# Waits for the semaphores of long landed loads move from the program's end to ahead of the last three stores

## The chip, the cores and the metric

The kernel runs on one Trainium2 chip, on 8 cores at once. Each core computes its own share and no core sends anything to another. The time is the device time in microseconds (us) of the slowest core. A core's profile tells, for each engine (TensorE as PE and PEld, VectorE as DVE, ScalarE as ACT, GpSimd as POOL, SyncE as SP), when each instruction began and how long it took. An engine's name with a q behind it (SPq, POOLq) means instructions that the engine's sequencer handles by itself: waits, DMA issues, drains.

## The reference, cut to what matters

One layer of a hybrid decoder is computed on 8 prompt sequences (2048 rows of width 1024) and 128 short sample sequences (4 rows each). Each core has one prompt sequence and 16 sample sequences (64 rows).

```python
h = rms_norm(x, g_norm) * (1 + scale) + shift          # scale, shift, gate from silu(c) @ w_ada + b_ada
p = h @ w_in                                           # (B, T, 3584), split in seven parts of 512
y_a = b_a * dwconv3(c_a * h_a) * silu(z_a)             # width 512
y_b = u_b * (tril(W_s) layer_norm(v_b) + b_s) * silu(z_b)
y = concatenate([y_a, y_b], -1) @ w_out
out = rms_norm(x + gate * y, g_final)
```

The outputs are the normed rows of prompt and samples, the last rows of the convolution's input, and the normed `v` rows of the samples.

## The kernel before, in words

The 16 prompt tiles (128 rows each) and the one sample tile of a core are worked off in five blocks (`BLOCKS`: 4, 4, 3 with the samples, 3, and 2 tiles). In each block `A1`, `A2`, `V` and `GB` make the projections and the gated product `yT`. The output projection of a block's tiles runs inside the next block: `C_mm` (matmuls), `C_s1` (gate and residual on DVE, line 736 to 739), `C_sq` and `C_s2` (the statistic of the final norm: ACT, DVE line 807, POOL line 809), `C_s3` (DVE line 818, then the store to `y_p`). The last block's two tiles, 0 and 1, end the program. Tile 1 is done in halves: `C_mm_half` twice, `C_end1` twice, then `C_end2` with two half stores.

The order of the work is written out by hand: each call of `op` appends an instruction to the stream of one engine, and each engine works its stream off in order. `Sched` finds from the tiles that each operation reads and writes which earlier ones it must wait for. Loads of weights and of the first activations are issued by POOL (46 DMAs on 40 semaphores, taken in rotation, `ndma`); later loads, transposes and every store are issued by SP (on 8 semaphores, in rotation). ACT issues none.

`Sched.emit` writes the program out. Its inner function `run` goes through one engine's stream; for each operation it collects in `need` one entry for each semaphore, with the largest value wanted (line 121 to 124), and emits one wait for each entry (line 128) that the engine has not waited for already (`seen`). A dict keeps the place of a key that was first put in, so a later and larger value takes the place of the first one.

At the end of SP's stream stands a `nop` that reads all output names (line 1137), so that SP waits for the 8 semaphores of its stores. Behind it, SP waits once more for the last value of each semaphore of each queue (line 158 to 164). It does this without regard to `seen`: 8 semaphores of SP and 40 of POOL. Then the block of streams ends: each engine drains, POOL collects the engines and sends them on (line 138).

The last stores in SP's stream, in order: tile 2 of the block before (`C_s3`), tile 0 of the last block (`C_s3(B, 0)`), and the two halves of its tile 1 (`C_end2`).

Of the kernel before, what the change touches and what calls it, by code (L numbers as in the profile page):

```python
# [17 lines left out]
BLOCKS = ((4, False), (4, False), (3, True), (3, False), (2, False))  # L18

class Op:  # L20
    __slots__ = ("eng", "fn", "deps", "is_dma", "needed", "sem", "val", "prev")

    def __init__(self, eng, fn, is_dma):
        self.eng = eng
        self.fn = fn
        self.is_dma = is_dma
        self.needed = False
        self.deps = []
        self.sem = None
        self.val = 0  # L30
        self.prev = None

class Sched:
    COMPUTE = ("pe", "act", "dve", "pool")
# [55 lines left out]
    def emit(self):  # L90
        nc = self.nc
        sems = {e: nc.alloc_semaphore(name=f"sem_{e}") for e in self.COMPUTE}
        dsems = {q: [nc.alloc_semaphore(name=f"dsem_{q}_{i}") for i in range(self.ndma[q])]
                 for q in self.QUEUES}
        for e in self.ALL:
            c = 0
            dmas = []
            for o in self.streams[e]:
                if o.is_dma:
                    n = self.ndma[e]  # L100
                    di = len(dmas)
                    o.sem = dsems[e][di % n]
                    o.val = 16 * (di // n + 1)
                    o.prev = dmas[di - n] if di >= n else None
                    dmas.append(o)
                elif o.needed:
                    c += 1
                    o.sem = sems[e]
                    o.val = c
        streams = self.streams  # L110
        stats = {}

        def run(e, eng):
            seen = {}
            nw = 0
            for o in streams[e]:
                need = {}
                waits = list(o.deps)
                if o.is_dma and o.prev is not None:
                    waits.append(o.prev)  # L120
                for d in waits:
                    key = d.sem.num
                    if key not in need or need[key][1] < d.val:
                        need[key] = (d.sem, d.val)
                for key, (sem, val) in need.items():
                    if seen.get(key, 0) >= val:
                        continue
                    eng.wait_ge(sem, val)
                    seen[key] = val
                    nw += 1  # L130
                ins = o.fn(eng)
                if o.is_dma:
                    ins.then_inc(o.sem, 16)
                elif o.needed:
                    ins.then_inc(o.sem, 1)
            stats[e] = (len(streams[e]), nw)

        with nc.Block() as block:
            @block.tensor
            def _(eng):  # L140
                run("pe", eng)

            @block.scalar
            def _(eng):
                run("act", eng)

            @block.vector
            def _(eng):
                run("dve", eng)

            @block.gpsimd
            def _(eng):
                run("pool", eng)

            @block.sync
            def _(eng):
                run("sp", eng)
                for q in self.QUEUES:
                    last = {}
                    for o in streams[q]:  # L160
                        if o.is_dma:
                            last[o.sem.num] = (o.sem, o.val)
                    for sem, val in last.values():
                        eng.wait_ge(sem, val)
        return stats

class Alloc:
# [23 lines left out]
def build_nc(limit=None):  # L191
# [36 lines left out]
    def op(eng, fn, r=(), w=(), dma=False):  # L228
        return S.op(eng, fn, reads=r, writes=w, dma=dma)
# [68 lines left out]
    def nxt(key, n):  # L298
        i = cnt[key] % n
        cnt[key] += 1  # L300
        return i
# [8 lines left out]
    def nstat():  # L310
        i = nxt("stat", 16)
        return stat[:, 16 * i:16 * i + 16], ("stat", i)
# [6 lines left out]
    def store(dst, src, r, name):  # L319
        op("sp", lambda e: e.dma_start(out=dst, in_=src), r=r, w=[name], dma=True)  # L320
        out_res.append(name)
# [388 lines left out]
    def C_mm(B, i, k0, k1):  # L710
        ti, P, kind = B.tiles[i]
        R = slice(64, 128) if kind == "s" else slice(0, 128)
        if k0 == 0:
            cst[(B.i, i)] += [nbank(), nbank()]
        b0, b1 = cst[(B.i, i)][1:3]

        def fn(pe):
            for k in range(k0, k1):
                for n, bk in ((0, b0), (1, b1)):
                    ii = pe.matmul(bk.t[R, :], lhsT=yT[B.y][:, k, ti * 128:ti * 128 + P], rhs=wout_bf[:, n, k, :],  # L720
                                   start=(k == 0), stop=(k == 7))
            return ii
        op("pe", fn, r=[("yT", B.y, k) for k in range(k0, k1)] + [("wout", 0), ("wout", 1)], w=[b0.res, b1.res])

    def C_s1(B, i, sq=True):
        ti, P, kind = B.tiles[i]
        R = slice(64, 128) if kind == "s" else slice(0, 128)
        (xt, xr), b0, b1 = cst[(B.i, i)]
        g = gate_s if kind == "s" else gate_p
        gr = [("gate_" + kind, n) for n in range(2)] + [("gate_h", n) for n in range(2)]  # L730
        ro = nxt("o", NOB)
        o, ores = ob[ro], ("o", ro)
        st, sres = nstat()

        def fn(e):
            e.tensor_tensor(out=o[R, 0:512], in0=b0.t[R, :], in1=g[R, 0:512], op=ALU.mult)  # L736
            return e.tensor_tensor(out=o[R, 512:1024], in0=b1.t[R, :], in1=g[R, 512:1024], op=ALU.mult)  # L737
        op("dve", fn, r=[b0.res, b1.res] + gr, w=[ores])
        op("dve", lambda e: e.tensor_tensor(out=o[R, :], in0=o[R, :], in1=xt[R, :], op=ALU.add),  # L739
           r=[ores, xr], w=[ores])  # L740
        cst[(B.i, i)] = (o, ores, st, sres)
        if sq:
            C_sq(B, i)
# [8 lines left out]
    def C_mm_half(B, i, n):  # L752
        ti, P, kind = B.tiles[i]
        bk = nbank()
        cst[(B.i, i)].append(bk)

        def fn(pe):
            for k in range(8):
                ii = pe.matmul(bk.t[:, :], lhsT=yT[B.y][:, k, ti * 128:ti * 128 + P], rhs=wout_bf[:, n, k, :],
                               start=(k == 0), stop=(k == 7))  # L760
            return ii
        op("pe", fn, r=[("yT", B.y, k) for k in range(8)] + [("wout", n)], w=[bk.res])

    def C_end1(B, i, n):
        if n == 0:
            ro = nxt("o", NOB)
            cend[i] = (ro,) + nstat()
            for h in range(2):
                S.alias(("oh", h), [("o", ro)])
        ro, st, sres = cend[i]  # L770
        (xt, xr), bk = cst[(B.i, i)][0], cst[(B.i, i)][1 + n]
        gr = [("gate_p", n), ("gate_h", n)]
        o = ob[ro]
        sl = slice(512 * n, 512 * n + 512)
        op("dve", lambda e: e.tensor_tensor(out=o[:, sl], in0=bk.t[:, :], in1=gate_p[:, sl], op=ALU.mult),
           r=[bk.res] + gr, w=[("oh", n)])
        op("dve", lambda e: e.tensor_tensor(out=o[:, sl], in0=o[:, sl], in1=xt[:, sl], op=ALU.add),
           r=[("oh", n), xr], w=[("oh", n)])
        op("act", lambda e: e.activation(out=junk[:, sl], in_=o[:, sl], func=AF.Square, scale=D ** -0.5,
                                         accum_out=st[:, 2 + n:3 + n]),  # L780
           r=[("oh", n)], w=[("ss", n), "junk"])
# [30 lines left out]
    def C_s3(B, i):  # L812
        ti, P, kind = B.tiles[i]
        R = slice(64, 128) if kind == "s" else slice(0, 128)
        o, ores, st, sres = cst[(B.i, i)]
        rs = st[R, 1:2]
        dst = y_s[0:64, :] if kind == "s" else y_p[(B.t0 + ti) * 128:(B.t0 + ti + 1) * 128, :]
        op("dve", lambda e: e.scalar_tensor_tensor(out=o[R, :], in0=o[R, :], scalar=rs, in1=gf_bc[R, :],  # L818
                                                   op0=ALU.mult, op1=ALU.mult),
           r=[ores, sres, "gf_bc"], w=[ores])  # L820
        store(dst, o[R, :], [ores], ("out_y", B.i, i))
# [178 lines left out]
    for b in range(nb):  # L1000
# [124 lines left out]
        if last:  # L1125
            C_mm(B, 0, 0, 7)
            C_mm(B, 0, 7, 8)
            C_s1(B, 0)
            C_mm_half(B, 1, 0)
            C_end1(B, 1, 0)  # L1130
            C_s2(B, 0)
            C_mm_half(B, 1, 1)
            C_end1(B, 1, 1)
            C_s3(B, 0)
            C_end2(B, 1)

# [59 lines left out]
```

## Time and profile before

| what | us |
|---|---|
| median of 3 runs | 337.69 |
| lowest and highest of them | 336.74 and 387.06 |
| span of the profiled execution, slowest core (3) | 337.4 |
| span of its fastest core (6) | 332.9 |
| PE busy in it | 289.6 (86%) |
| DVE busy in it | 191.1 (57%) |
| ACT, POOL busy in it | 114.4 (34%), 111.5 (33%) |

The page gives the profiled execution's span as its own time; there is no other figure for that execution. The span is from the first to the last instruction of a core. Waits, drains, DMA issues and other instructions of the sequencers are not counted as busy. A wait's row starts when the wait is satisfied.

### The profile page before, as it was taken

What the parts mean: (1) busy time and instruction counts of PE and PEld (TensorE: products, weight loads), DVE (VectorE), ACT (ScalarE), POOL (GpSimd) and SP (SyncE); (2) the same over time, 40 slices, a digit from 0 to 9 for tenths busy, and PEclk for the clock granted to TensorE, in tenths of its full rate; (3) what the DMA queues carried; (4) which work ended last, traced back from release to release, by engine and by line L of the source; (5) the groups of instructions that cost most, each with busy time, mean ns of one, the idle gap of its engine ahead of it and who ended that gap; (6) DMA issues with size and microseconds to landing.
All of it is one profiled execution on the core that took longest, in us unless ns stands there. A gap on an engine that the chain in (4) does not pass through costs nothing.

```text
span 337.4 us, 5521 instructions; the slowest of 8 cores (332.9 to 337.4 us)
## 1 busy us (share of the span) xinstructions
PE 289.6 (86%) x1723; PEld 148.2 (44%) x1723; DVE 191.1 (57%) x355; ACT 114.4 (34%) x207; POOL 111.5 (33%) x164
## 2 busy tenths in 40 slices
PE   0345739999999999999999999999999999998840
PEld 0222314444444444444455454446555558764420
DVE  0351015445573554287878839478746657476881
ACT  2511014207452234313543156524224523321330
POOL 7493055213523531042326342313322131241210
PEclk9999958999999999999999999999999999999995
DMA  6999999999998984349335725115560012346223
GB/s 160 210 157 173 162 164 151 160 190 255 208 207 151 174 158 82 100 82 315 121 96 153 191 90 158 54 62 80 172 187 2 31 64 69 119 99 184 99 87 126
DMA packets 22992, 46.47 MB, mean 138 GB/s; under 512 B 10930, under 2 KB 11314, under 8 KB 21940
## 3 DMA queue, kind: packets, MB, share of 16 engines
q0 software_dynamic: 6624, 21.24, 35.5%
q1 hardware_dynamic: 16340, 24.89, 26.0%
q8 instruction: 14, 0.23, 0.3%
q14 instruction: 14, 0.11, 0.1%
HBM read 50.76 MB, written 8.85 MB: 177 GB/s over the span
## 4 chain that ended last, share of the span: by engine, by line
PE 59%; DMA 25%; DVE 5%; issue 4%; POOL 3%; DVEq 1%; ACT 1%; SPq 1%; POOLq 0%; ACTq 0%
PE pb L489 36%; PE pb L720 14%; DMA win_bf<-win_l 12%; DMA wada<-wada_l 10%; PE pb L608 7%; DMA xa<-x_s 2%; DVE ob L818 1%; PE pb L672 1%; POOL xa L317 1%; DMA hT<-xn 1%; DVE ob L736 1%; DVE ob L737 1%; DVE tmp L682 0%; PE pb L415 0%; POOL wh L355 0%
## 5 line engine op out<-in xcount | busy, mean ns | idle before, releaser
L489 PE MATMUL pb<-hT,win_bf 128*128 128x512 bf16 (+3 forms) x680 | 126.0, 342 | 1.6 <-DMA win_bf<-win_l 1.3
L489 PEld LDWEIGHTS pb<-hT,win_bf 128*128 128x128 bf16 x680 | 66.0, 98 | 57.9 <-issue 2.8
L720 PE MATMUL pb<-wout_bf,yT 128*128 128x512 bf16 (+1 forms) x256 | 58.1, 379 | 2.8 <-DVE tmp L663 1.3
L489 PE MATMUL pb<-hT,wh 128*128 128x512 bf16 (+3 forms) x280 | 55.9, 363 | 2.8 <-DVE hT L435 2.8
L565 POOL TENSOR_TENSOR yT<-tmp,tmp 128x512 bf16<-128x512 f32 (+3 forms) x20 | 23.3, 1164 | 61.4 <-DVE tmp L560 32.3
L489 PEld LDWEIGHTS pb<-hT,wh 128*128 128x128 bf16 x280 | 28.2, 101 | 29.3 <-issue 9.8
L546 DVE SCALAR_TENSOR_TENSOR tmp<-spad,pv,tmp 128x512 f32<-128x512 f32 (+2 forms) x40 | 27.0, 674 | 21.0 <-ACT tmp L537 13.8
L692 POOL TENSOR_TENSOR yT<-tmp,tmp 128x512 bf16<-128x512 f32 (+3 forms) x20 | 22.0, 1099 | 49.8 <-DVE tmp L682 24.7
L720 PEld LDWEIGHTS pb<-wout_bf,yT 128*128 128x128 bf16 (+1 forms) x256 | 23.9, 98 | 30.6 <-issue 3.7
L749 ACT ACTIVATE junk<-ob 128x1024 bf16<-128x1024 f32 (+1 forms) x16 | 16.9, 1053 | 40.3 <-DVE ob L739 40.3
L608 PE MATMUL pb<-wv_bf,hT 128*128 128x512 bf16 (+1 forms) x136 | 30.3, 379 | 0.0
L392 DVE TENSOR_SCALAR xn<-xa,stat 128x1024 bf16<-128x1024 f32 (+1 forms) x17 | 13.7, 806 | 26.7 <-POOL stat L385 26.7
L431 ACT ACTIVATE hT<-hT,shT,aT 128x384 bf16<-128x384 bf16 (+2 forms) x28 | 18.0, 696 | 25.6 <-DVE aT L480 22.6
L537 ACT ACTIVATE tmp<-spad,pv 128x512 f32<-128x512 f32 (+2 forms) x20 | 12.7, 636 | 39.4 <-DVE spad L526 28.9
L526 DVE TENSOR_TENSOR spad<-pb,tmp 128x512 f32<-128x512 f32 (+2 forms) x20 | 11.7, 584 | 22.6 <-PE pb L489 11.0
L660 ACT ACTIVATE tmp<-pb 128x512 f32<-128x512 f32 (+3 forms) x20 | 10.3, 513 | 35.5 <-PE pb L489 35.5
L739 DVE TENSOR_TENSOR ob<-ob,xc 128x1024 f32<-128x1024 f32 (+1 forms) x15 | 18.4, 1225 | 6.8 <-DMA xc<-x_p 4.5
L381 ACT ACTIVATE junk<-xa 128x1024 bf16<-128x1024 f32 (+1 forms) x17 | 17.9, 1054 | 12.5 <-DMA xa<-x_p 11.9
L809 POOL TENSOR_TENSOR stat<-stat,mhalf 128x1 f32<-128x1 f32 x16 | 9.5, 596 | 37.2 <-DVE stat L807 24.5
L818 DVE SCALAR_TENSOR_TENSOR ob<-ob,stat,gf_bc 128x1024 f32<-128x1024 f32 (+1 forms) x16 | 20.5, 1279 | 1.5 <-POOL stat L809 1.4
L638 ACT ACTIVATE vn_bf<-pb,stat 128x512 bf16<-128x512 f32 x16 | 11.3, 774 | 27.6 <-DVE stat L632 16.4
L608 PEld LDWEIGHTS pb<-wv_bf,hT 128*128 128x128 bf16 (+1 forms) x136 | 13.3, 99 | 15.8 <-issue 0.4
(96 smaller groups left out, 255.0 us busy)
## 6 DMA issues: line engine op xcount, KB each, us to landing
y_p<-ob SPq DMA_DIRECT2D x15, 512.0 KB, 2.8
xc<-x_p SPq DMA_DIRECT2D x14, 512.0 KB, 6.5
wada<-wada_l POOLq DMA_DIRECT2D x6, 1024.0 KB, 34.7
xa<-x_p POOLq DMA_DIRECT2D x10, 512.0 KB, 38.4
win_bf<-win_l POOLq DMA_DIRECT2D x17, 256.0 KB, 41.7
xa<-x_p SPq DMA_DIRECT2D x8, 512.0 KB, 6.6
wout_bf<-wout_l POOLq DMA_DIRECT2D x2, 1024.0 KB, 59.4
wh<-winh_l POOLq DMA_DIRECT2D x4, 256.0 KB, 26.6
```

What stands on the lines that cost most here:

```text
L381: op("act", lambda e: e.activation(out=junk[0:P, :], in_=xa[ra][0:P, :], func=AF.Square, accum_out=ss), r=[("xa", ra)], w=[sres, "junk"])
L392: op("dve", lambda e: e.tensor_scalar(out=xn[rn][0:P, :], in0=xa[ra][0:P, :], scalar1=rs, scalar2=None, op0=ALU.mult), r=[("xa", ra), sres ...
L431: op("act", lambda e, k=k: e.activation(out=hb[:, k, 0:B.NP], in_=hb[:, k, 0:B.NP], func=AF.Identity, scale=aT[:, k, 0:1], bias=shT[:, k, ...
L489: ii = pe.matmul(bk.t[:, 0:B.N], lhsT=wsl(m, k), rhs=hT[B.h][:, k, 0:B.N], start=(k == 0), stop=(k == 7))
L546: ii = e.scalar_tensor_tensor(out=o[:, 0:NP], in0=spad[j][:, tp:tp + NP], scalar=cw(j, tp), in1=a[:, 0:NP], op0=ALU.mult, op1=ALU.add)
L565: op("pool", lambda e: e.tensor_tensor(out=yT[B.y][:, j, 0:N], in0=c2[:, 0:N], in1=sg[:, 0:N], op=ALU.mult), r=[c2r, sgr], w=[("yT", B.y, j)])
L608: ii = pe.matmul(bk.t[0:P, :], lhsT=hT[B.h][:, k, ti * 128:ti * 128 + P], rhs=wv_bf[:, k, :], start=(k == 0), stop=(k == 7))
L692: op("pool", lambda e: e.tensor_tensor(out=yT[B.y][:, 4 + j, 0:N], in0=tU[:, 0:N], in1=mb[:, 0:N], op=ALU.mult), r=[tUr, mbr], w=[("yT", B ...
L720: ii = pe.matmul(bk.t[R, :], lhsT=yT[B.y][:, k, ti * 128:ti * 128 + P], rhs=wout_bf[:, n, k, :], start=(k == 0), stop=(k == 7))
L739: op("dve", lambda e: e.tensor_tensor(out=o[R, :], in0=o[R, :], in1=xt[R, :], op=ALU.add), r=[ores, xr], w=[ores])
L749: op("act", lambda e: e.activation(out=junk[R, :], in_=o[R, :], func=AF.Square, accum_out=st[R, 0:1]), r=[ores], w=[sres, "junk"])
L818: op("dve", lambda e: e.scalar_tensor_tensor(out=o[R, :], in0=o[R, :], scalar=rs, in1=gf_bc[R, :], op0=ALU.mult, op1=ALU.mult), r=[ores, s ...
```

## The change

Four things are done. A new operation, a `nop` with the flag `settle`, is put into SP's stream behind tile 2's store and ahead of tile 0's store of the last block; an operation with this flag first waits for the last value of each semaphore of the queues other than its own. The program's last loop on SP skips each wait that `seen` already holds. `run` returns `seen` for it. And in `need`, on every engine, a semaphore whose value is raised goes to the end of the order of waits (`need.pop`).

```diff
@@ class Op:
-    __slots__ = ("eng", "fn", "deps", "is_dma", "needed", "sem", "val", "prev")
+    __slots__ = ("eng", "fn", "deps", "is_dma", "needed", "sem", "val", "prev", "settle")
...
+        self.settle = False
@@ run(e, eng)
                 need = {}
+                if o.settle:
+                    for q in self.QUEUES:
+                        if q != e:
+                            for d in streams[q]:
+                                if d.is_dma:
+                                    need[d.sem.num] = (d.sem, d.val)
                 waits = list(o.deps)
                 if o.is_dma and o.prev is not None:
                     waits.append(o.prev)
                 for d in waits:
                     key = d.sem.num
                     if key not in need or need[key][1] < d.val:
+                        need.pop(key, None)
                         need[key] = (d.sem, d.val)
...
             stats[e] = (len(streams[e]), nw)
+            return seen
@@ block.sync
-                run("sp", eng)
+                seen = run("sp", eng)
                 for q in self.QUEUES:
                     last = {}
                     for o in streams[q]:
                         if o.is_dma:
                             last[o.sem.num] = (o.sem, o.val)
                     for sem, val in last.values():
-                        eng.wait_ge(sem, val)
+                        if seen.get(sem.num, 0) < val:
+                            eng.wait_ge(sem, val)
@@ build_nc, last block
             C_s2(B, 0)
             C_mm_half(B, 1, 1)
             C_end1(B, 1, 1)
+            op("sp", lambda e: e.nop()).settle = True
             C_s3(B, 0)
             C_end2(B, 1)
```

## Rows read from the trace of the kernel before

**Rows 1.** Spans of the cores: us from first to last instruction, granted clock

```profile
core 1: 333.9 us, clock 0.970
...
core 3: 337.4 us, clock 0.973
...
core 6: 332.9 us, clock 0.972
```

**Rows 2.** Stretches of core 3: us, busy time of each engine (xinstructions), clock, DMA

```profile
core 3: us, PE busy (x) PEld busy (x) DVE busy (x) ACT busy (x) POOL busy (x), PEclk, DMA share, GB/s
...
50.00:307.00 257.00, 254.93 (x1443) 129.63 (x1442) 159.01 (x293) 96.12 (x176) 80.63 (x96) 0.99 0.59 134
307.00:322.40 15.40, 12.60 (x80) 6.89 (x78) 13.57 (x25) 4.10 (x8) 3.71 (x6) 1.00 0.33 115
322.40:329.10 6.70, 2.25 (x11) 0.82 (x9) 6.36 (x9) 2.60 (x6) 0.55 (x1) 1.00 0.20 79
329.10:333.70 4.60, 0.00 (x0) 0.00 (x0) 1.57 (x3) 0.00 (x0) 0.55 (x1) 0.52 0.59 228
333.70:337.40 3.70, 0.00 (x0) 0.00 (x0) 0.00 (x0) 0.00 (x0) 0.00 (x0) 0.50 0.01 2
```

**Rows 3.** The block's end, line 138, core 3: count, ns (min/median/max), first and last start

```profile
L138 POOLq EVENT_SEMAPHORE  x2: 17/17/17, 336.9 to 337.3; - x2
...
L138 POOLq DRAIN  x1: 4419/4419/4419, 329.4 to 329.4; - x1
...
L138 SPq DRAIN  x1: 13/13/13, 336.9 to 336.9; - x1
L138 SPq EVENT_SEMAPHORE  x1: 17/17/17, 337.4 to 337.4; - x1
```

**Rows 4.** SP's last waits by line, stretches 333.0, 333.73, 334.05, 334.75 us onward

```profile
L128 SPq EVENT_SEMAPHORE  x2: 17/17/17, 333.0 to 333.7; - x2
...
L128 SPq EVENT_SEMAPHORE  x6: 17/17/17, 333.8 to 334.0; - x6
...
L1137 SPq NOP  x1: 18/18/18, 334.1 to 334.1; - x1
...
L164 SPq EVENT_SEMAPHORE  x48: 17/17/17, 334.1 to 336.8; - x48
...
L164 SPq EVENT_SEMAPHORE  x12: 17/17/17, 334.1 to 334.7; - x12
...
L164 SPq EVENT_SEMAPHORE  x36: 17/17/17, 335.1 to 336.8; - x36
```

**Rows 5.** The same two stretches of line 164 on core 0

```profile
L164 SPq EVENT_SEMAPHORE  x12: 17/17/17, 332.4 to 333.0; - x12
...
L164 SPq EVENT_SEMAPHORE  x36: 17/17/17, 333.4 to 335.1; - x36
```

**Rows 6.** Timeline of SP: start, us, instruction, around the last stores

```profile
322.49 0.33 SPq L320 DMA_DIRECT2D y_p<-ob  x1
...
329.21 0.33 SPq L320 DMA_DIRECT2D y_p<-ob  x1
...
331.64 0.33 SPq L320 DMA_DIRECT2D y_p<-ob  x1
```

**Rows 7.** POOL's last loads in its timeline; landing times of line 317's loads

```profile
53.10 1.17 POOL L317 DMA_DIRECT2D wada<-wada_l  x2
...
DMA to landing us min/median/max: 6.4/39.6/76.6
```

**Rows 8.** SP's waits of line 128 between 148.6 and 148.9 us

```profile
L128 SPq EVENT_SEMAPHORE  x6: 17/17/17, 148.6 to 148.9; - x6
```

**Rows 9.** Chain that ended last, from 329 us: start, us, what

```profile
329.42 0.59 POOLq L138
...
330.24 1.27 DVEq L138
```

**Rows 10.** PE's waits of line 128: all, and one group of three

```profile
L128 PEldq EVENT_SEMAPHORE  x254: 51/51/51, 11.4 to 320.8; - x127
...
L128 PEldq EVENT_SEMAPHORE  x3: 51/51/51, 315.9 to 316.1; - x3
```

**Rows 11.** POOL's drain at the block's end on core 0

```profile
L138 POOLq DRAIN  x1: 4421/4421/4421, 327.7 to 327.7; - x1
```

## The prediction

> **What bounds the kernel now.** I read the spans of the cores first. All eight run the same program, from 332.9 to 337.4 us, and core 3 is the slowest [rows 1]. Its stretches show three regimes: up to 307 us PE is busy 254.93 of 257.00 us and sets the pace; from 307 to 329.1 us DVE does (13.57 of 15.40 us, then 6.36 of 6.70); after that all engines fall silent, and in the last 3.7 us none of them has an instruction [rows 2]. The change touches this last stretch, so I read next who ends it. The instructions of the block's end say it: SP's drain starts at 336.9, POOL's collecting wait comes in the same tenth, and all are released at 337.4 [rows 3]. So SP is the last to arrive, and from its arrival to the end 0.5 us pass. What SP does before that is in its waits: the wait for the last store is satisfied at 333.7, then come six more waits of line 128 to 334.0, the `nop` at 334.1, and 48 waits of line 164 from 334.1 to 336.8 [rows 4]. All 48 are for transfers long done, and nothing else runs beside them. SP's own instructions are the end of the critical path for 3.2 us, from 333.7 to 336.9.
>
> **The price of one wait.** The 36 waits from 335.1 to 336.8 follow each other in 1.7 / 35 = 0.05 us, the twelve from 334.1 to 334.7 too [rows 4]. Between the twelfth and the rest lies a hole of 0.4 us that no row explains; core 0 has it at the same place, 333.0 to 333.4 [rows 5]. So 48 x 0.05 + 0.35 = 2.75 us (0.35 is what the hole has above one usual step), which is 336.9 less 334.1 within the rounding. The duration column shows only 17 ns for a wait; by it the 48 would cost 48 x 0.017 = 0.8 us. I take the distance of the starts, since that is what SP's drain had to wait for. The Trainium skill says why the two differ (Perfetto Trace Analysis, section Per-engine timelines, Sequencer-only Instruction): the profiler reports only the execution, and neither the fetch and decode before it nor the push behind it. The trace agrees: 0.017 us shown, 0.05 us from start to start. By the column alone the forecast would be about 2 us later.
>
> **The change part by part.**
>
> *Removed: the 48 waits of line 164.* After the change `seen` holds every value that they ask for. POOL's 40 are waited for by the new `nop`. SP's 8 semaphores carry as their last transfers SP's last eight DMAs, and these are all stores (the small state store, `y_s`, and six to `y_p`), so the `nop` of line 1137 has waited for each. None remain: -2.75 us on SP.
>
> *Moved by `need.pop`, at the program's end.* The `nop` of line 1137 reads 21 stores over 8 semaphores. Before, the last store's semaphore stood second in the order, where its first use had put it, so six waits came behind it: 333.8 to 334.0 [rows 4]. Now the order is that of the last use, the last store's wait is last, and the six are passed while SP waits anyway: -6 x 0.05 = -0.3 us.
>
> *SP's new arrival.* 333.7, then the `nop` and the drain at 0.05 us each: 333.8 instead of 336.9. That is -3.1 us by SP alone.
>
> *What is late next.* POOL must drain before it collects. Its drain starts at 329.42 [rows 9] and takes 4.419 us on core 3 [rows 3], so it ends at 333.84; 4.421 us on core 0 [rows 11], and all eight cores lie between 4.417 and 4.421. It depends on nothing in SP's tail. So SP and POOL arrive nearly together, POOL later by some 0.04 us on core 3. POOL's collecting wait can start at about 333.9 instead of 336.9: the step is worth -3.05 us, and the last 0.05 us go to POOL. Bounds: not more than 3.1 (SP's own), and at least 2.4 if the hole of 0.35 and the reordering's 0.3 come back.
>
> *Added: the settling waits.* SP issues tile 2's store at 322.49 for 0.33 us and then has nothing until the wait for tile 0's rows is over, at 329.1; its store is issued at 329.21 [rows 6]. That is 6.3 us of cover. At most 40 waits stand in it; by my reading 32, because eight of POOL's semaphores were waited for at their last value by earlier loads of SP (five of the six waits at 148.6 to 148.9 are such [rows 8]). 40 x 0.05 + 0.4 for the hole = 2.4 us; 32 give 2.0. SP is through by 325.2 at the latest. Cost: nothing, hidden by the 6.3 us in which DVE and ACT make tile 0's rows. Without that cover it would be 2.4 us. Each wait must also be satisfied on the spot: the last loads are issued at 53.10 with 1.17 us for the two, and no load of line 317 takes more than 76.6 us [rows 7], so all have landed by 54.3 + 76.6 = 131 us. Queued behind the settling `nop` are only the last three stores and the end.
>
> *The hole.* If it belongs to a place in the instruction stream, I count it 30 instructions behind tile 2's store (three times three for the last three stores with their waits, eight waits, the `nop`, twelve of line 164). In the changed stream the thirtieth instruction is one of the settling waits, under cover. If it belongs to the waits themselves, it goes there too. The Trainium skill (Runtime: NRT & Kernel Launch, section Instruction fetch mechanics) says that instructions are streamed in blocks in program order and that crossing a boundary is mostly hidden. The same place on two cores agrees with a place in the stream; that it is hidden is not so here if this is a crossing, since 0.4 us lie bare. By that rule the hole could not come back under another name, and rival 1 below would keep POOL's part alone.
>
> *`need.pop` in the rest.* It removes no wait and adds none. It changes only the order in front of an operation that has several waits, where a semaphore's value was raised after another had been entered. Going through DVE's chain behind 307 us I find none that changes. On PE, 43 instructions have more than one wait before them (one with three [rows 10]); a step there is 0.1 us (315.9, 316.0, 316.1). The bounds: a gain cannot exceed PE's idle time, 257.00 - 254.93 = 2.07 us [rows 2]; a loss cannot exceed 43 x 0.11 = 4.7 us, if every order turned against it with nothing running. I take nothing, because most wait lists keep their order (the eight tiles of `hT` raise DVE and ACT in turn and leave them as they stood) and PE is 99% busy while the sequencer waits ahead.
>
> **The sum.** 337.4 - 3.05 = 334.35 for the profiled span. The median is 0.3 us above the span, so 334.65; I forecast 334.6 us, 0.9% less.
>
> **The rivals.**
>
> 1. *The end keeps a part.* POOL's row is rough, and the hole could fall behind the last store. If POOL were ready 0.3 us later than its drain row says, or the hole came back with 0.4 us, the gain would be 2.4 to 2.75: 335.0 to 335.3. For it: POOL is already within 0.05 us of being the bound. Against: the drains of eight cores agree within 4 ns, and the hole would have to lie seven or more instructions behind the place that I count.
>
> 2. *The change does nothing for the time.* The 48 waits would have to lie beside something that ends at 336.9 as well. Then 337.7. Against: the stretch behind 333.7 shows no engine and a DMA share of 0.01 [rows 2], and POOL's collecting wait follows SP's drain at once [rows 3].
>
> 3. *Slower: the new order of waits on PE.* Behind a wait that is satisfied last, each other wait that stands after it costs 0.1 us of bare time. More than 3.05 / 0.11 = 28 of the 43 groups would have to turn against PE for a loss over the kernel before; all 43 give 4.7 - 3.05 = +1.6, that is 339.3. For it: PE is the bound for 257 us. Against: it takes most groups at once, and many are not touched.
>
> **How the numbers follow.** Forecast (gain 2.9 to 3.2): 0.80. Rival 1: 0.09. Rival 2: 0.05. Rival 3: 0.03. The rest, 0.03, is a gain above 3.2 from the new order in the middle, up to the 2.07 us above. The lower run, 336.74, less 3.1 gives 333.6; with something for the order, the range starts at 333.3. Upward it takes in rival 1 (335.3) with half a microsecond for the runs' own spread: 335.9. Rivals 2 and 3, 0.08, are left out. A measurement of this kernel can tell some 2% from no change, which is 6.75 us. No case gains that (3.1 + 2.07 = 5.2): 0.01 for faster. The worst listed loss is 1.6 us: 0.01 for slower. Within 2%: 0.98.
>
> **What would show it.** Right: line 164 has no rows; some 32 to 40 waits of line 128 stand on SP between 322.8 and 325.2, 0.05 us apart; tile 0's store still leaves 0.1 us behind its DVE rows; the last wait before the `nop` is the last store's, and SP's drain follows in 0.1 us; POOL's drain keeps 4.42 us and ends within 0.2 us of SP's. Wrong: waits of line 164 left; a hole between the last store's landing and SP's drain; POOL's drain longer; or PE's idle time from 50 to 307 us changed by more than 1 us.

## The result

The changed kernel is faster by 1.0%: the ratio of its runs to those of the kernel before is 0.990, 95% interval [0.987, 0.993], with 334.26 and 332.85 us against a median of 337.69 us (the plain quotient of these times is 0.988, inside the interval). Runs in which the cores of one die showed a lower granted clock, 360.35 and 384.57 us of the changed kernel among them, are left out here and in all medians below. Two more sets of the unchanged text of this kernel, on the chip beside the kernel before, gave 0.992 [0.990, 0.994], 334.49 against 337.42 us, and 0.989 [0.987, 0.991], 333.61 against 337.29 us. The forecast was 334.6 us and 0.9%.

The page of the profile after: span 332.7 us; PE 288.1 us busy (87%), DVE 191.0, ACT 114.8, POOL 111.2. Core 1 is the slowest here. The spans of the cores (us, granted clock):

```profile
core 1: 332.7 us, clock 0.969
...
core 3: 328.3 us, clock 0.976
```

The view of one line shows what became of SP's waits on core 1 (count, ns of one, first and last start). The lines answer to [rows 4]: line 128 is now line 136, the final `nop` line 1148, and the waits of line 164 are gone; the new line 174 has no row. First the settling waits, all of them and then on either side of their hole, with the settling `nop` behind them; then the waits behind the last store, with the final `nop`.

```profile
L136 SPq EVENT_SEMAPHORE  x32: 17/17/17, 321.2 to 323.1; - x32
...
L136 SPq EVENT_SEMAPHORE  x30: 17/17/17, 321.2 to 322.7; - x30
...
L136 SPq EVENT_SEMAPHORE  x2: 17/17/17, 323.1 to 323.1; - x2
...
L1144 SPq NOP  x1: 18/18/18, 323.2 to 323.2; - x1
...
L136 SPq EVENT_SEMAPHORE  x6: 17/17/17, 330.3 to 330.6; - x6
...
L136 SPq EVENT_SEMAPHORE  x1: 17/17/17, 331.4 to 331.4; - x1
...
L136 SPq EVENT_SEMAPHORE  x1: 17/17/17, 332.0 to 332.0; - x1
...
L1148 SPq NOP  x1: 18/18/18, 332.1 to 332.1; - x1
```

There are 32 settling waits, as counted from the code. Thirty stand in front of the hole (322.7 to 323.1) and two behind it. Six waits for old stores are passed from 330.3 to 330.6, while the last store is on its way; the last store's own wait is the last one, at 332.0. Then the block's end, which answers to [rows 3]:

```profile
L147 POOLq EVENT_SEMAPHORE  x2: 17/17/17, 332.2 to 332.6; - x2
...
L147 POOLq DRAIN  x1: 4419/4419/4419, 327.7 to 327.7; - x1
...
L147 SPq DRAIN  x1: 13/13/13, 332.1 to 332.1; - x1
L147 SPq EVENT_SEMAPHORE  x1: 17/17/17, 332.6 to 332.6; - x1
```

SP's drain stands at 332.1, 0.1 us behind the last store's wait, where it was 3.2 us before. POOL's drain runs from 327.74 and takes 4.419 us, so it ends at 332.16, 0.02 us behind SP's drain; POOL's collecting wait follows at 332.20. SP's timeline around its last stores answers to [rows 6]:

```profile
320.81 0.33 SPq L330 DMA_DIRECT2D y_p<-ob  x1
...
327.54 0.33 SPq L330 DMA_DIRECT2D y_p<-ob  x1
...
329.97 0.33 SPq L330 DMA_DIRECT2D y_p<-ob  x1
```

Tile 0's store leaves 6.73 us behind tile 2's, against 6.72 before (329.21 - 322.49): the settling waits in between hold nothing up.

The measure for the rest of this document is the **tail** of a core: from the start of the wait for the last store (so from its landing, as SP sees it) to the core's end. It is read from the starts in the trace, to a hundredth of a us. Before, it is 3.71 us on each of the eight cores (core 3: 333.71 to 337.42); after, it is 0.62 to 0.68. It is better than the span as a measure here, because the spans of eight cores that run the same program lie 4.5 us apart and differ from one execution to the next.

### The profile page after: what moved, and what is told of

It reads as the page before. It is cut to its first block, busy times and chain, and to the rows that moved or that the text cites. A ratio compares the mean times of both kernels' runs of the same rounds, so it can differ in the third digit from the quotient of the medians.

```text
span 332.7 us, 5506 instructions; the slowest of 8 cores (328.3 to 332.7 us)
## 1 busy us (share of the span) xinstructions
PE 288.1 (87%) x1723; PEld 148.0 (44%) x1723; DVE 191.0 (57%) x355; ACT 114.8 (34%) x207; POOL 111.2 (33%) x164
## 4 chain that ended last, share of the span: by engine, by line
PE 66%; DMA 14%; DVE 7%; issue 5%; POOL 4%; ACT 1%; DVEq 1%; SPq 1%; POOLq 0%; ACTq 0%
PE pb L499 41%; PE pb L730 14%; DMA wada<-wada_l 11%; PE pb L618 8%; DMA xa<-x_s 2%; PE pb L682 1%; DVE ob L828 1%; DVE st L633 1%; DMA hT<-xn 1%; POOL yT L702 1%; POOL stat L395 1%; POOL xa L327 1%; DVE ob L746 1%; DVE ob L747 1%; POOL wh L365 0%
## 5 line engine op out<-in xcount | busy, mean ns | idle before, releaser
L499 PE MATMUL pb<-hT,wh 128*128 128x512 bf16 (+3 forms) x280 | 54.5, 357 | 2.7 <-DVE hT L445 2.7
L670 ACT ACTIVATE tmp<-pb 128x512 f32<-128x512 f32 (+3 forms) x20 | 10.3, 516 | 35.4 <-PE pb L499 35.4
L425 PE MATMUL pb<-ident,xn 128*128 128x128 bf16 x64 | 6.3, 262 | 16.7 <-POOL stat L393 11.6
```

The lines of the kernel that those rows point to most:

```text
L499: ii = pe.matmul(bk.t[:, 0:B.N], lhsT=wsl(m, k), rhs=hT[B.h][:, k, 0:B.N], start=(k == 0), stop=(k == 7))
```

## The experiments

The theory on trial (T): SP's waits behind the last store's landing are paid in full, one by one, and those under other work cost nothing; the new order of waits is worth its 0.3 us at the end and nothing elsewhere. A rival (M) came up with the first comparison: on the mean over the cores, the last store was issued at 329.06 us in the profile before and at 327.73 us in the one after, 1.3 us earlier, as if the new order of waits had sped up the middle too.

| kernel | tail on the eight cores | last store issued, median core | median time | ratio [95%] |
|---|---|---|---|---|
| before | 3.71 | 328.91 | | 1 |
| after, first profile | 0.62 to 0.68 | 327.99 | 333.56 | 0.990 [0.987, 0.993] |
| e0_again | 0.62 to 0.65 | 328.49 | 334.49 | 0.992 [0.990, 0.994] |
| e1_no_pop | 0.92 | 327.35 | 334.71 | 0.993 [0.991, 0.995] |
| e2_pop_only | 3.39 | 328.11 | 336.73 | 0.999 [0.997, 1.000] |
| e3_skip_only | 2.90 to 2.91 | 328.06 | 336.57 | 0.998 [0.996, 1.000] |
| e4_settle_last | 0.62 | 327.78 | 334.67 | 0.992 [0.990, 0.995] |
| e5_192_waits | 0.62 to 0.63 | 330.84 | 337.80 | 1.001 [0.999, 1.002] |
| e6_pool_longer | 0.95 to 1.24 | 327.51 | 334.62 | 0.993 [0.991, 0.995] |
| e7_no_last_pow | 0.33 | 326.97 | 333.61 | 0.990 [0.987, 0.992] |
| e8_pool_nops | 0.33 | 327.57 | 333.78 | 0.989 [0.987, 0.991] |
| e9_again | 0.62 to 0.68 | 328.04 | 333.61 | 0.989 [0.987, 0.991] |

The median time of the kernel before, run beside them, was 337.42 us for e0 to e3, 337.67 for e4 to e7 and 337.29 for e8 and e9.

**e0_again**, the changed kernel once more.

> The changed kernel once more, beside the kernel before on the same chip. Theory T (tail alone): 3.05 us faster, ratio 0.991; the time from the start to the issue of the last store is the same as before on the median over the cores, within 0.5 us. Theory M (the new order of waits also speeds the middle): ratio 0.987 to 0.988, and the last store is issued about 1 us earlier on the median over the cores, as in the first profile of the changed kernel.

The ratio is 0.992 and the gain 337.42 - 334.49 = 2.93 us. That is T's (0.991) and not M's (0.987 to 0.988). In this profile the last store is issued at 328.49 us on the median core, 0.42 us earlier than before, so within T's half microsecond.

**e1_no_pop**, the changed kernel with the old order of waits.

```diff
                     if key not in need or need[key][1] < d.val:
-                        need.pop(key, None)
                         need[key] = (d.sem, d.val)
```

> The changed kernel without the new order of waits (need.pop taken out everywhere). Both theories: six waits come back behind the last store's wait, 0.3 us, and SP's drain is last again by that much; POOL's drain is through before it. T: 0.25 us slower than the changed kernel, 2.75 us faster than before, ratio 0.992. M: 1 us more is lost in the middle, ratio 0.995.

SP's waits behind the last store and the block's end, core 5:

```profile
L135 SPq EVENT_SEMAPHORE  x6: 17/17/17, 331.0 to 331.2; - x6
...
L146 POOLq EVENT_SEMAPHORE  x2: 17/17/17, 331.4 to 331.7; - x2
...
L146 SPq DRAIN  x1: 13/13/13, 331.3 to 331.3; - x1
```

Six waits stand behind the last store's (which is satisfied at 330.9) and SP's drain at 331.3. The tail is 0.92 us on all cores, 0.24 to 0.30 more than with the new order: the order is worth that at the end. In the middle no loss is seen: the last store is issued at 327.35 us, earlier than in any profile of the changed kernel.

**e2_pop_only**, the kernel before with the new order alone.

```diff
                     if key not in need or need[key][1] < d.val:
+                        need.pop(key, None)
                         need[key] = (d.sem, d.val)
```

> The kernel before with the new order of waits alone: 48 waits of the program's end stay where they were. T: 0.3 us faster than before (ratio 0.999), all of it between the last store's landing and the nop. M: 1.3 us faster (ratio 0.996), with the last store issued 1 us earlier.

The 48 waits of the end on core 5 (line 165 in this kernel):

```profile
L165 SPq EVENT_SEMAPHORE  x48: 17/17/17, 331.9 to 334.6; - x48
...
L129 SPq EVENT_SEMAPHORE  x1: 17/17/17, 331.8 to 331.8; - x1
```

Between the last store's wait (331.8) and the 48 stands only the `nop` now. The tail is 3.39 us on every core, 0.32 less than before, and the ratio 0.9985 is T's (0.999) and not M's (0.996). With e1 this decides against M: profiles with the new order have their last store's issue at 327.99, 328.49, 328.11 and 328.04 us (after, e0, e2, e9), those with the old one at 328.91, 327.35 and 328.06 (before, e1, e3). The 1.3 us of the first comparison were the spread between executions.

**e3_skip_only**, the changed kernel without the settling `nop` and without the new order; what is left is that SP repeats no wait.

```diff
-                        need.pop(key, None)
...
-            op("sp", lambda e: e.nop()).settle = True
```

> Only the skipping of waits that SP has made already: no settling nop, no new order. Of 48 waits at the end 16 go (SP's 8 and the 8 of POOL's that SP had waited for), 32 stay behind the last store, and the hole of 0.4 us stays with them. T and M: 16 x 0.05 = 0.8 us faster than before, ratio 0.998; the end shows 32 waits over 32 x 0.05 + 0.35 = 1.95 us. If a wait that is long satisfied cost less than its 0.05 us, or the hole belonged to a semaphore and not to a place in the stream, the hole would be gone or stand at another count: by the stream it stands 30 instructions behind tile 2's store, thus before the thirteenth of these waits.

The waits of the program's end on core 7, all and on either side of the hole:

```profile
L173 SPq EVENT_SEMAPHORE  x32: 17/17/17, 331.8 to 333.8; - x32
...
L173 SPq EVENT_SEMAPHORE  x12: 17/17/17, 331.8 to 332.4; - x12
...
L173 SPq EVENT_SEMAPHORE  x20: 17/17/17, 332.8 to 333.8; - x20
```

Sixteen of the 48 waits are gone and 32 are left; the tail is 2.91 us instead of 3.71, so 0.80 us for 16 waits, 0.05 each. The hole again stands behind the twelfth, though the twelfth wait is now for another semaphore. In the changed kernel it stands behind the thirtieth settling wait. Counted from SP's first row, it is between the 204th and the 205th row in all of them. It belongs to a place in the stream.

**e4_settle_last**, the settling `nop` behind the last store.

```diff
-            op("sp", lambda e: e.nop()).settle = True
             C_s3(B, 0)
             C_end2(B, 1)
+            op("sp", lambda e: e.nop()).settle = True
```

> The changed kernel with the settling nop behind the last store instead of ahead of tile 0's store. The 32 waits and the hole, 32 x 0.05 + 0.35 = 1.95 us, then lie beside the last store's way to its landing (2.07 to 2.3 us from its issue, 0.33 of it the issue itself, so 1.7 to 1.9 us of cover), and eight waits of the final nop and the drain follow, 0.5 us. By the theory (SP's own steps set the end, cover by cover): 0.4 to 0.7 us from the landing to SP's drain instead of 0.1, so 0.3 to 0.6 us slower than the changed kernel and 2.5 us faster than before, ratio 0.993. Rival (any wait that stands behind the last store is paid in full): 1.95 us slower than the changed kernel, ratio 0.997.

SP on core 3, from the last store's issue to its drain:

```profile
329.67 0.33 SPq L330 DMA_DIRECT2D y_p<-ob  x1
...
L136 SPq EVENT_SEMAPHORE  x32: 17/17/17, 330.0 to 332.0; - x32
...
L136 SPq EVENT_SEMAPHORE  x8: 17/17/17, 332.1 to 332.4; - x8
...
L147 SPq DRAIN  x1: 13/13/13, 332.5 to 332.5; - x1
```

Eight waits follow the 32 without a stop, so the last store had landed by then, and the tail no longer shows the price; the way from the last store's issue to its wait does: 2.75 us on every core, against 2.04 to 2.40 (median 2.23) in the first profile after. So the place costs about 0.5 us, as T worked out, and not 1.95: most of the settling fits beside the last store's way to memory. The times (0.992) can't tell half a microsecond; the trace can.

**e5_192_waits**, with 160 waits more in the settling `nop`.

```diff
+                if o.settle:
+                    for _ in range(4):
+                        for sem, val in need.values():
+                            eng.wait_ge(sem, val)
                 ins = o.fn(eng)
```

> The changed kernel with the settling nop's 40 semaphores waited for four more times each, 192 waits instead of 32. By the theory they take 192 x 0.05 + one or two holes of 0.35 = 10.0 to 10.3 us, against 6.2 us of cover between tile 2's store and tile 0's rows; tile 0's store leaves 3.8 to 4.1 us late, the two half stores behind it 0.44 us apart, so the last store is issued 2.2 to 2.6 us late and the end moves by that: nearly back at the time before, ratio 0.998 to 1.000. Rival (a wait repeated for a value already seen costs little, or the stores are not held): no change to the changed kernel, ratio 0.991.

SP on core 5: tile 2's store, the settling waits up to the second hole and behind it, the `nop`, tile 0's store:

```profile
322.12 0.33 SPq L334 DMA_DIRECT2D y_p<-ob  x1
...
L136 SPq EVENT_SEMAPHORE  x30: 17/17/17, 322.5 to 324.0; - x30
...
L136 SPq EVENT_SEMAPHORE  x2: 17/17/17, 324.4 to 324.4; - x2
...
L142 SPq EVENT_SEMAPHORE  x126: 17/17/17, 324.5 to 330.7; - x126
...
L142 SPq EVENT_SEMAPHORE  x34: 17/17/17, 331.1 to 332.7; - x34
...
L1148 SPq NOP  x1: 18/18/18, 332.8 to 332.8; - x1
...
332.93 0.33 SPq L334 DMA_DIRECT2D y_p<-ob  x1
```

The 192 waits take 332.8 - 322.5 = 10.3 us with two holes. Tile 0's store leaves 10.81 us behind tile 2's instead of 6.73, so 4.1 us late, and the last store (333.91) 11.79 us behind it instead of 9.16: 2.6 us late. Both are as T worked out. The end moves by more than the last store: from tile 2's store to the end it is 15.48 us on the median core, against 12.01 in the changed kernel and 14.94 before. That is 3.5 us more where 2.2 to 2.6 were expected. Three stores that had left within 2.4 us now leave within 1 us, and the last one's way from its issue to its wait lengthens to 3.05 us on this core (3.0 to 3.4 on all, median 3.07, against 2.23): 2.6 + 0.8 = 3.5 us in all. This second term was not foreseen. That the stores' crowding lengthens the way was not tried by itself; in e7, where the three leave within 1.7 us, the way is 2.27 to 2.60 us. The ratio, 1.0005 with the interval [0.999, 1.002], can't tell this from the 0.998 to 1.000 that was expected. The cover is real, it ends at 6.2 us, and what goes past it holds tile 0's store back.

**e6_pool_longer**, two memsets on POOL behind its last pow.

```diff
            r=[sres, "mhalf"], w=[sres])
+        for q in range(2):
+            op("pool", lambda e, q=q: e.memset(tmpb[q][:], 0.0), w=[("tmp", q)])
         rows = slice((B.t0 + ti) * 128, (B.t0 + ti + 1) * 128)
```

> The changed kernel with two memsets of 128x512 fp32 on POOL behind its last pow. They lie beside work of DVE and SP that does not need them. By the theory POOL's drain is within 0.05 us to 0.3 us of being the last to arrive, so the end moves by what they take, less 0.0 to 0.3 us: with 0.4 to 0.6 us for each, 0.6 to 1.2 us slower than the changed kernel, ratio 0.993 to 0.995, SP's drain 0.6 to 1.2 us ahead of POOL's collecting wait. Rival (POOL's drain is long over; its row is not to be trusted): no change, ratio 0.991.

POOL's last instructions on core 7, and the block's end:

```profile
327.50 0.55 POOL L802 TENSOR_TENSOR stat<-stat,mhalf 128x1 f32<-128x1 f32 x1 [2.31 <-DVE stat L800]
328.00 0.99 POOL L805 MEMSET tmp<- 128x512 f32 x2
...
L147 POOLq EVENT_SEMAPHORE  x2: 17/17/17, 332.9 to 332.9; - x2
...
L147 POOLq DRAIN  x1: 4929/4929/4929, 327.9 to 327.9; - x1
...
L147 SPq DRAIN  x1: 13/13/13, 331.9 to 331.9; - x1
```

The memsets end 0.94 us behind the pow (328.99 against 328.05). POOL's drain now ends at 332.81, 0.9 us behind SP's, and POOL's collecting wait follows it at once: POOL's drain is a true bound. The tail grows from 0.65 to 1.23 us on this core, by 0.58 us where 0.6 to 1.2 were expected. It is less than the 0.94 us because POOL's two instructions at the end, the collecting wait and the release, now lie 0.08 us apart and not 0.37. That led to e8. The drain ends 3.83 us behind POOL's last instruction. Before it was 3.84 on every core; on core 3 the last instruction is this one, and the drain ends at 333.84:

```profile
329.44 0.55 POOL L792 TENSOR_TENSOR stat<-stat,mhalf 128x1 f32<-128x1 f32 x1 [2.31 <-DVE stat L790]
```

**e7_no_last_pow**, without POOL's last pow.

```diff
-        op("pool", lambda e: e.tensor_tensor(out=rs, in0=rs, in1=mhalf[:, 0:1], op=ALU.pow),
-           r=[sres, "mhalf"], w=[sres])
         rows = slice((B.t0 + ti) * 128, (B.t0 + ti + 1) * 128)
```

> The changed kernel with POOL's last pow left out: the last tile is scaled by its mean square instead of the inverse root. POOL's last instruction is then the pow of tile 0, 2.9 us earlier, and POOL's drain ends some 2.9 us earlier, far ahead of SP. The chain from DVE to POOL to DVE shortens to two DVE instructions, so the last store is issued about 0.8 us earlier. By the theory the end follows the last store's landing by 0.62 us on every core (none with 0.65), and the time is 0.8 us less than the changed kernel, ratio 0.989. Rival (the drain holds for a fixed time behind the last store or the last DMA and not behind POOL's last instruction): POOL's drain ends where it did and the end gains less than 0.1 us.

On core 7:

```profile
324.72 0.55 POOL L817 TENSOR_TENSOR stat<-stat,mhalf 128x1 f32<-128x1 f32 x1 [5.62 <-DVE stat L815]
...
L147 POOLq EVENT_SEMAPHORE  x2: 17/17/17, 331.5 to 331.6; - x2
...
L147 POOLq DRAIN  x1: 4417/4417/4417, 324.7 to 324.7; - x1
...
L147 SPq DRAIN  x1: 13/13/13, 331.5 to 331.5; - x1
```

POOL's drain goes with POOL's last instruction: it ends at 329.1, 3.84 us behind the pow that is now the last, and 2.4 us ahead of SP. The rival falls. The last store leaves 1.73 us behind tile 0's instead of 2.43, so 0.70 us earlier where 0.8 was expected. The tail is 0.33 us on all cores, not 0.62: again POOL's two last instructions lie 0.08 us apart. The time does not gain these 0.29 us: in the four runs of this kernel it is 1.81 to 1.88 us above the slowest core's span, in every other run that has both figures 1.50 to 1.65.

**e8_pool_nops** and **e9_again**: four no-operations on POOL, and the changed kernel beside it.

```diff
             op("sp", lambda e: e.nop()).settle = True
+            for _ in range(4):
+                op("pool", lambda e: e.nop())
```

> The changed kernel with four no-operations on POOL, put ahead of its last two pows, where POOL waits anyway. In the kernel before and the changed one POOL's collecting wait and its release at the block's end lie 0.37 us apart; with two memsets more on POOL, and with one pow less, they lay 0.08 us apart. Theory H (as on SP, a hole of 0.3 to 0.4 us stands at a fixed count of instructions in POOL's stream, and by chance it falls between these two): the four no-operations move the hole ahead of the drain, where POOL idles; the two lie 0.08 us apart on all cores, the end follows the last store's landing by 0.33 us where SP is last, and by 0.36 where POOL is, instead of 0.62 and 0.65; 0.29 us faster than the changed kernel, ratio 0.991. Rival (the distance depends on which engine comes last or how long POOL has been idle): it stays at 0.37 us, ratio 0.992.

> The changed kernel beside the one with four no-operations on POOL, on the same chip. 0.62 to 0.65 us from the last store's landing to the end on every core; 0.29 us slower than the other by theory H, equal by its rival; ratio 0.992 to the kernel before.

The edit puts the four no-operations behind the pow of tile 0 and ahead of the last pow alone, not ahead of both; POOL waits at that place too, 2.31 us for DVE.

The block's end on core 0 of e8:

```profile
L1146 POOLq NOP  x4: 13/13/17, 324.4 to 324.5; - x4
...
L147 POOLq EVENT_SEMAPHORE  x2: 17/17/17, 331.8 to 331.9; - x2
...
L147 POOLq DRAIN  x1: 4419/4419/4419, 327.2 to 327.2; - x1
```

and on core 5 of e9:

```profile
L147 POOLq EVENT_SEMAPHORE  x2: 17/17/17, 331.3 to 331.7; - x2
```

The tail is 0.33 us on all eight cores of e8 (0.325 to 0.335), 0.62 to 0.68 on those of e9. So 0.29 us of the block's end was a hole in POOL's stream that stood, by chance, between the collecting wait and the release. Counted from POOL's first row, 320 rows stand ahead of it before the change and after. By this count it falls between the two memsets in e6 and behind the last no-operation in e8, where POOL waits; e7 has only 319 rows, so there it lies behind the last one, outside the span but not, by the figures above, outside the time. On the tail the 0.29 us of e8 are shown; in the time they are not: both kernels have the ratio 0.989, the medians are 333.78 us for e8 and 333.61 for e9, and the interval of 0.002, some 0.6 us, is twice the step.

## Why the prediction was right, and where it was not

*The price of one wait.* Right. 0.05 us from start to start: 16 waits less were 0.80 us, 192 took 10.3 us with two holes. The duration column (17 ns) would have forecast 0.27 us for the sixteen.

*The 48 waits and the order of the last eight.* Right, each by itself. The tail lost 3.71 - 3.39 = 0.32 us by the order (e2; 0.3 was taken), 0.80 by the sixteen repeated waits (e3), and the rest, 3.71 - 0.32 - 0.80 - 0.65 = 1.94, by the move of 32 waits and their hole under cover (32 x 0.05 + 0.35 = 1.95). In all 3.71 - 0.65 = 3.06 us on a core where POOL is last; 3.05 was the sum. Where SP is last it is 3.71 - 0.62 = 3.09, and 3.1 was the figure for SP alone. The medians of the three sets of times differ by 4.1, 2.9 and 3.7 us; the intervals of all three take in 3.05 us (ratio 0.991), the third only just. So it is the tail that bears out the sum, and the times do no more than agree with it.

*What is late next.* Right, as a near tie. POOL's drain is the last to arrive on three of the eight cores, 1, 4 and 7, and costs 0.02 to 0.06 us there; e6 shows that it sets the end when it is longer. On the others, core 3 among them, for which it was worked out, SP is last. Which of the two it is hangs on the last store's way from its issue to its wait: 2.04 to 2.07 us on cores 1, 4 and 7, and 2.22 to 2.40 on the rest. Rival 1 falls with it: a tail of 0.62 to 0.68 us leaves no room for its 0.3 us or more.

*The settling waits under cover.* Right: 32 of them in 2.0 us, and tile 0's store was as early as before. e5 shows the price without cover.

*The hole.* Right to the instruction: the thirtieth. It belongs to the place, since four different semaphores stand behind it in these kernels. What goes with it is in the DMA packets of the traces. Each core has a queue named instruction; a packet of 8192 bytes on it begins 1.0 to 1.5 us behind the start of SP's hole, on all eight cores of all twelve profiles, and again behind the second hole of e5 (1.0 to 1.3). Behind the start of POOL's hole one begins after 1.0 to 1.4 us in every kernel but e6 and e7. The count of packets in the span follows. It is 14 before and after; e5 has one more for SP's second hole; e6 and e8 have one more because POOL's hole has moved ahead of the drain; in e7 the last packet begins 1.5 to 1.8 us behind POOL's last row. The rows of the changed kernel, e5 and e8:

```profile
q14 instruction: 14, 0.11, 0.1%
...
q14 instruction: 15, 0.12, 0.1%
...
q14 instruction: 15, 0.12, 0.1%
```

So a fetch of instructions goes with each hole. What the sequencer does in the 0.35 us, which lie ahead of the packet, no row shows. The Trainium skill (Runtime: NRT & Kernel Launch, section Instruction fetch mechanics) speaks of blocks of 256 instructions and of a crossing that is mostly hidden. If the hole is such a crossing, the runs differ from it: in e5 128 waits lie between two holes (2 + 126), and 0.35 us of each lie bare.

*`need.pop` in the rest.* Right as far as the runs can tell: nothing that stands out of the spread (e1, e2). Rival 3 has no place. A gain of 1 us in the middle, as M had it, is outside e2's interval; a few tenths of a microsecond either way are not.

*From the span to the time.* Wrong, without harm to the forecast. The prediction put the median 0.3 us above the profiled span, as if both were of one execution. The profiled runs of later kernels have both figures: 334.26 against 332.7 us, 334.48 against 332.9, 333.37 against 331.8. A time is 1.5 to 1.65 us more than the span of the slowest core in every run but those of e7. So the profiled execution before took about 337.4 + 1.55 = 338.95 us (an estimate from these figures), 1.3 us more than the median; its core 3 was late. The forecast held because the gain was taken from the median in the end.

*The block's end.* The prediction took the 0.5 us from SP's arrival to the end as given. 0.29 us of it was a second hole, on POOL (e8). The prediction followed only SP's hole, and looked for no other on the engine that it made the last one.

## What to carry to other kernels

Look at the last instructions of the engine that arrives last, waits included: an engine that is idle by the busy column can still be the end of the critical path, and here 54 waits for things long done were 3 of 337 us. Waits that only confirm what must be true at the end belong where their engine idles anyway, ahead of the last work and not behind it; the cover is counted from the stores on either side. In e5 the 4.1 us that went past it held tile 0's store back in full, and the end by 3.5 us. To judge a step of a few tenths, measure the stretch that it touches on every core; the time as a whole resolves about half a microsecond here at best.

## What the runs showed of the hardware that was not expected

A sequencer that only passes waits and no-operations stops for 0.35 to 0.4 us at fixed places in its stream: on SP between its 204th and 205th row in every kernel here, and 128 waits later in e5. A packet of 8192 bytes on the queue named instruction follows each time. The same kind of stop sat between POOL's last two instructions (0.37 us apart instead of 0.08); a few instructions more put it where POOL waits anyway, and one pow less put it behind the program's last row. And POOL's drain at the end of the program ended 3.83 to 3.84 us behind the end of POOL's last instruction in every profile here, so in this kernel POOL's last instruction must be over nearly 4 us before the others arrive, or POOL ends the program.
